# A recurrent stage whose 64-wide products are issued in four quarters of the array, with part of the weight splits on GpSimd

## The chip, the cores and the metric

The kernel runs on one core of one Trainium2 chip. The metric is device time in microseconds, the median of three executions. Engines are named as in the profile: PE is TensorE, PEld its weight loads, DVE VectorE, ACT ScalarE, POOL GpSimd, SP the queue that issues the weight DMAs.

## What is computed

One inference step of a one-layer hybrid decoder: RWKV-7 time mixing, a chunked spatial-gating MLP and memory cross-attention run side by side, are merged by gates, and a gated feed-forward follows. There are 256 prompt positions and 8 sample sequences of 8 positions, 320 columns in all. The part that matters here is the recurrence of the time mixing, for each of 16 heads of width 64:

```
def step(S, inp):
    r_t, w_t, k_t, v_t, av_t, bv_t = inp
    sa = jnp.einsum('bhvk,bhk->bhv', S, av_t)
    S = S * w_t[:, :, None, :] + sa[..., None] * bv_t[:, :, None, :] + v_t[..., None] * k_t[:, :, None, :]
    return S, jnp.einsum('bhvk,bhk->bhv', S, r_t)
...
bonus = jnp.sum(r_h * k_h * r_k.astype(f32), axis=-1, keepdims=True) * v_h
out = (yn + bonus.reshape(B, T, W)) * g
```

## The kernel before, in words

**Stages.** The program goes through memory keys and values, the in-projection, attention, the recurrent stage, the last branch, the out-projection and the feed-forward. In all of them TensorE multiplies weight tiles by 320 activation columns. Each float32 weight unit of 1 MB is brought in by SP (line 198), rounded by ScalarE to `hi` (`hi_unit`, line 211) and the remainder taken by VectorE as `lo` (`lo_unit`, line 218); the products hi×hi, hi×low and lo×hi stand in lines 246, 247 and 255 of `pe_group_steps`. Both `raw` and `hi`/`lo` have two buffers. A unit is split once the unit two before it is used up, and TensorE needs its `lo` at the third of its eight steps.

**The recurrent stage.** Eight rounds i, each for a pair of heads (one in partitions 0 to 63, one in 64 to 127). The recurrence is computed in chunks of 64 positions: four of the prompt (c = 0 to 3) and one for the sample group (c = 4). A round is a written-out order of small products, named in the table `PR`: the triangular factors A, B, Cb, Bk, Ck, transposes (beT, vT, kaT, alT), the squarings that invert the triangle (A2 to Q4 and RT), their application to z (Z0 to Z3), the states S0 to S3 one after another, S4 for the sample group, the correction X, and the output y. `heads` (line 1165) issues each chunk as two 64x64 matmuls, head 0 in rows and columns 0 to 63 of the array, head 1 in rows and columns 64 to 127. A float32 matmul is two records in the trace.

**The order on TensorE.** Between the small products stand six weight units of the branch and gate products, 48 steps of six 320-column matmuls. The table `STEPS` says how many of them `begin` issues ahead of which product, so that TensorE has work while another engine evacuates. A small product writes to a ring of three PSUM banks (4, 5, 7); it waits until the product three earlier is evacuated, and for the products that it reads. Bank 6 holds y and the gate product g. Banks 0 to 3 belong to the weight products.

**The others.** VectorE evacuates nearly all products (lines 906, 915, 930), in the order of `wkv_dve`, and between them takes the six `lo` splits (`weights_low(0)` to `(5)`), four branch sums (`add_branch`), and prepares the next pair: `prepare_logs`, whose last result "logs" lets ScalarE take the exponentials, `prepare_k`, `prepare_norm`, `prepare_al`, `prepare_ops`. ScalarE, in the order of `prepare_act`, takes the four transposes out, the tanhs, the exponentials, a square root, and the `hi` splits wherever the table `UNIT_END` puts them: the fourth comes after the exponentials and the root. GpSimd only issues DMAs: small weights, the sample states, the stores of the states, and once after round 3 the reload of `bh` and `bl`.

## Time and profile before

| | us |
|---|---|
| median of three runs | 2425.95 |
| lowest, highest | 2424.97, 2426.15 |
| span of the profiled execution | 2425.4 |
| recurrent stage in it, first to last small product | 551.1 to 1147.7 |

The profiled execution is known by its span alone, 0.55 us below the median of the runs. In the timeline a row is a run of equal instructions: start, duration from the first start to the last end, engine, line, operation, operands, count, and in brackets the engine's idle time ahead of it with what ended it. Matmuls overlap, so the pace of a group is read from the start of one row to the start of the next, not from the duration of one. `64*64 64x64` means rows and columns of the array in use, then the shape of the moving operand.

### The profile page before, as it was taken

The numbers are of one execution on the slowest core, as the hardware profiler recorded it, in microseconds if no ns is written. First come the engines' busy times: TensorE is split into PE (matmuls) and PEld (weight loads), VectorE is DVE, ScalarE is ACT, GpSimd is POOL, SyncE is SP. The second block draws the span as 40 slices with busy tenths as digits, with TensorE's granted clock in tenths as the row PEclk, the third lists the DMA queues.
The fourth block names the chain that finished last, engine by engine and source line by source line (L and its number), as shares of the span: only waits on it lengthen the run. The fifth ranks groups of instructions, "written<-read, shape, count | busy, mean of one in ns | idle before, by whom it ended". The sixth has DMA issues, their size and how long they took to land.

```text
span 2425.4 us, 48608 instructions
## 1 busy us (share of the span) xinstructions
PE 2375.4 (98%) x19598; PEld 2272.1 (94%) x19598; DVE 1467.3 (60%) x2060; ACT 893.6 (37%) x1038; POOL 130.5 (5%) x200
## 2 busy tenths in 40 slices
PE   8999999999999999999999998999999999999998
PEld 6899999898988888888999988999999999999998
DVE  5645444555677666776544446666666666566576
ACT  6433344343333333332434344333333333333334
POOL 3000001000000010000000011000000000000003
PEclk9999999999999999999999999999999999999999
DMA  7544486342333233322444632444444444444443
GB/s 266 192 155 152 152 292 238 103 140 84 96 99 95 92 126 100 97 87 93 143 149 151 201 121 88 157 155 138 156 156 142 152 154 140 143 159 148 156 139 109
DMA packets 282189, 346.67 MB, mean 143 GB/s; under 512 B 6957, under 2 KB 240733, under 8 KB 280907
## 3 DMA queue, kind: packets, MB, share of 16 engines
q1 hardware_dynamic: 272315, 308.44, 39.1%
q0 software_dynamic: 9712, 36.30, 4.6%
q8 instruction: 104, 1.70, 0.3%
q14 instruction: 26, 0.21, 0.0%
q10 hardware_dynamic: 32, 0.01, 0.0%
HBM read 333.83 MB, written 10.89 MB: 142 GB/s over the span
## 4 chain that ended last, share of the span: by engine, by line
PE 86%; DVE 8%; issue 3%; ACT 2%; DMA 1%; DVEq 0%; SPq 0%; ACTq 0%
PE bank L246 20%; PE bank L255 20%; PE bank L247 20%; PE bank L1165 5%; PE bank L227 4%; PE bank L228 4%; PE bank L229 4%; DVE work L906 1%; ACT hi L211 1%; DVE lo L218 1%; PE bank L1181 1%; PE bank L511 1%; DVE q L833 1%; PE bank L512 1%; PE bank L518 1%
## 5 line engine op out<-in xcount | busy, mean ns | idle before, releaser
L218 DVE TENSOR_TENSOR lo<-raw,hi 128x2048 fp32r<-128x2048 f32 x286 | 655.8, 2293 | 505.9 <-ACT hi L211 479.7
L246 PE MATMUL bank<-ah,hi 128*128 128x320 f32 x3200 | 958.1, 313 | 0.2 <-DVE al L532 0.2
L247 PE MATMUL bank<-al,hi 128*128 128x320 f32 x3200 | 945.8, 309 | 0.0
L211 ACT ACTIVATE hi<-raw 128x2048 fp32r<-128x2048 f32 x286 | 548.0, 1916 | 926.3 <-PE bank L255 678.6
L246 PEld LDWEIGHTS bank<-ah,hi 128*128 128x128 f32 x3200 | 600.8, 188 | 13.1 <-issue 9.8
L247 PEld LDWEIGHTS bank<-al,hi 128*128 128x128 f32 x3200 | 601.1, 188 | 0.4
L255 PE MATMUL bank<-ah,lo 128*128 128x320 f32 x3200 | 547.5, 311 | 0.0
L255 PEld LDWEIGHTS bank<-ah,lo 128*128 128x128 f32 x3200 | 487.2, 188 | 4.0 <-issue 0.8
L227 PE MATMUL bank<-bh,hi 128*128 128x320 f32 x704 | 218.7, 311 | 0.2 <-DVE work L2279 0.2
L229 PE MATMUL bank<-bh,lo 128*128 128x320 f32 x704 | 217.5, 309 | 0.0
L228 PE MATMUL bank<-bl,hi 128*128 128x320 f32 x704 | 217.5, 309 | 0.0
L1165 PE MATMUL bank<-work 64*64 64x64 f32 (+2 forms) x3680 | 166.0, 236 | 5.4 <-DVE work L906 4.3
L1165 PEld LDWEIGHTS bank<-work 64*64 64x64 f32 x3680 | 134.0, 134 | 35.8 <-issue 24.6
L227 PEld LDWEIGHTS bank<-bh,hi 128*128 128x128 f32 x704 | 132.2, 188 | 0.6 <-issue 0.6
L228 PEld LDWEIGHTS bank<-bl,hi 128*128 128x128 f32 x704 | 132.2, 188 | 0.0
L229 PEld LDWEIGHTS bank<-bh,lo 128*128 128x128 f32 x704 | 132.1, 188 | 0.0
L2279 DVE TENSOR_TENSOR work<-work,bank 128x320 f32<-128x320 f32 x176 | 85.6, 487 | 56.7 <-PE bank L229 47.1
L246 PE MATMUL bank<-bh,hi 128*128 128x320 f32 x384 | 118.0, 320 | 0.0
L2253 DVE SCALAR_TENSOR_TENSOR rw<-rw,prm 128x336 f32<-128x336 f32 x176 | 100.2, 569 | 22.2 <-DVE rw L2251 1.4
L247 PE MATMUL bank<-bl,hi 128*128 128x320 f32 x384 | 113.6, 309 | 0.0
L906 DVE TENSOR_TENSOR work<-work,bank 128x512 f32<-128x512 f32 (+3 forms) x56 | 28.9, 517 | 97.6 <-PE bank L1165 95.7
L246 PEld LDWEIGHTS bank<-bh,hi 128*128 128x128 f32 x384 | 72.1, 188 | 2.3
(372 smaller groups left out, 2036.2 us busy)
## 6 DMA issues: line engine op xcount, KB each, us to landing
raw<-in_w_in SPq DMA_DIRECT2D x98, 1024.0 KB, 5.2
raw<-in_w_up SPq DMA_DIRECT2D x88, 1024.0 KB, 5.1
raw<-in_w_down SPq DMA_DIRECT2D x44, 1024.0 KB, 5.1
raw<-in_w_branch SPq DMA_DIRECT2D x24, 1024.0 KB, 5.4
raw<-in_w_out SPq DMA_DIRECT2D x16, 1024.0 KB, 5.6
raw<-in_w_mem_k SPq DMA_DIRECT2D x8, 1024.0 KB, 5.6
raw<-in_w_mem_v SPq DMA_DIRECT2D x8, 1024.0 KB, 5.2
work<-in_cache_mem_k POOLq DMA_DIRECT2D x8, 1024.0 KB, 6.7
```

What stands on the lines that cost most here:

```text
L211: act.activation(hi[c % NS][:, :], raw[c % 2][:, :], ACT.Copy).then_inc(S("hi_done"), 1)
L218: dve.tensor_tensor(lo[c % NS][:, :], raw[c % 2][:, :], hi[c % NS][:, :], ALU.subtract)\
L227: pe.matmul(out, a_hi, b_hi, start=first, stop=False)
L228: pe.matmul(out, a_hi, b_lo, start=False, stop=False)
L229: return pe.matmul(out, a_lo, b_hi, start=False, stop=last)
L246: pe.matmul(out, w, xh[:, 8 * h + k, :], start=h + k == 0, stop=False)
L247: pe.matmul(out, w, xl[:, 8 * h + k, :], start=False, stop=False)
L255: last = pe.matmul(out, w, xh[:, 8 * h + k, :], start=False, stop=h == units - 1 and k == 7)
L906: vv.do(dve.tensor_tensor(o, a, b, op), sem)
L1165: last = pe.matmul(out[r, :], a[r, :], b[r, :], start=start and m == 0, stop=stop and m == len(pairs) - 1, **kw)
L2253: vv.do(dve.scalar_tensor_tensor(out=o, in0=x, scalar=w, in1=o, op0=ALU.mult, op1=ALU.add), "gate_conv" if j == 2 and q % 8 == 3 else None)
L2279: dve.tensor_tensor(f, f, bank[b][:, 0:T], ALU.add).then_inc(S(f"tile_out{b}"), 1)
```

## The change

Chunks 0 and 1 are now "turned": products that come from per-position operands are written to the other head's half of the partitions (`into_chunk`), and read back across (`out_of_chunk`). An upright product uses quarters (rows 0 to 63, columns 0 to 63) and (64 to 127, 64 to 127) of the array, a turned one the other two quarters, and the two kinds go to different banks. A with B, beT with Cb, Bk with Ck, vT with kaT, and the z, k and alpha terms of all states are issued as such alternating pairs, ten or eleven chunk products in a group; six of the ten are upright. `beCs` goes to bank 6, which thereby is a fourth bank. The states keep a local part (St, Ss) and are chained by one product each; S0 has no product of its own. Two chunks of y are issued among the matmuls of S4, bank 6 against the ring. X is parted into X1 and X. The three last `lo` splits of a round go from VectorE to GpSimd, ahead of its state stores. The product `bonus` comes first in the round and is copied out by ScalarE; VectorE multiplies it in SBUF later. Of the step table, S0 and X lose their steps, S1 to S3 have three each, and the four of Z2 go inside alT. `prepare_logs` is parted, and "logs" comes after the evacuation of St and Ss.

```diff
-        def lo_unit(dve, c, k=0, i=0, pk=None):
+        def lo_unit(dve, c, k=0, i=0, pk=None, in_turn=False):
             dve.wait_ge(S("hi_done"), lin(c + 1, k, i))
+            if in_turn:
+
+                dve.wait_ge(S("lo_done"), lin(c, k, i))
...
+        TURNED = (0, 1)
+        UPRIGHT = (2, 3, 4)
...
-        for _n in ["A", "bonus", "B", "beT", "Cb", "A2", "B2", "Bk", "vT", "RT1", "B4", "Ck", "kaT", "RT2", "s0t",
-                   "Q", "QT", "Z0", "Z0s", "Q2", "QT2", "XB", "Z1", "QT4", "alT", "Z2", "z", "za", "ssq", "Z3", "X4", "G",
-                   "S0", "S1", "S2", "S4", "S3", "X", "g", "mean", "trp", "var", "tr0", "tr1"]:
+        for _n in ["bonus", "ABt", "ABs", "beCt", "beCs", "A2", "B2", "BCt", "BCs", "RT1", "B4", "vkt", "vks", "RT2", "s0t",
+                   "Q", "QT", "Z0", "Z0s", "Q2", "QT2", "XB", "Z1", "QT4", "alT", "Z2", "z", "za", "ssq", "Z3", "X4", "St", "Ss",
+                   "S1", "X1", "S2", "S4", "S3", "X", "g", "mean", "trp", "var", "tr0", "tr1"]:
...
-            return bank[6] if name == "g" else bank[RING[PR[name] % 3]]
+            return bank[6] if name in ("g", "beCs") else bank[RING[PR[name] % 3]]
...
+                for h in (3, 4, 5):
+                    lo_unit(pool, U_BR[j // 4] - 24 * (j // 4) + h + 2, 6, j, in_turn=True)
...
+
+        def prepare_shifted(dve, vv, j):
             vv.do(dve.tensor_tensor(ldx, cum, ldx, ALU.subtract), "logs")
             vv.do(dve.tensor_scalar(av, av, 0.5, 0.5, ALU.mult, ALU.add))
...
-        STEPS = {"A": 8, "A2": 3, "RT1": 3, "RT2": 3, "Q": 3, "XB": 3, "Z2": 4, "Z3": 4, "S0": 2, "S1": 2, "S2": 2, "S3": 1, "X": 2,
+        STEPS = {"bonus": 8, "A2": 3, "RT1": 3, "RT2": 3, "Q": 3, "XB": 3, "alT": 4, "Z3": 4, "S1": 3, "S2": 3, "S3": 3,
                  "g": 5, "mean": 2, "var": 1}
-        Y_STEPS = 3
+        HELD = {"alT": 4, "g": 3}
...
+                for name, cs in (("ABt", TURNED), ("ABs", UPRIGHT)):
+                    k, states = 64 * len(cs), tuple(c for c in cs if c < NCK)
+                    ps(name)
+                    part(t_ad, name, 0, cs, m_ad)
+                    part(t_bd, name, k, cs, m_bd)
+                    part(t_bo, name, k, states, m_bo, "ring_out")
+                for name, cs in (("beCt", TURNED), ("beCs", UPRIGHT)):
+                    k = 64 * len(cs)
+                    ps(name)
+                    vv.do(dve.tensor_copy(zc3[:, cs[0]:cs[-1] + 1, 0:64], c3(pbank(name)[:, 0:k])))
+                    tt(zc3[:, cs[0]:cs[-1] + 1, 64:128], c3(pbank(name)[:, k:2 * k]), m_in[:, cs[0]:cs[-1] + 1, :], ALU.mult, "ring_out")
                 tt(c5(t_rt), c5(t_ad), bmid(m_id[:, :], NC), ALU.add)
                 plain(t_a2, "A2")
                 plain(t_b2, "B2")
-                masked(t_bk, "Bk", m_st)
+                for name, cs in (("BCt", TURNED), ("BCs", UPRIGHT)):
+                    ps(name)
+                    part(t_bk, name, 0, cs, m_st)
                 weights_low(0)
                 plus(t_rt, "RT1")
                 plain(t_bd, "B4")
-                masked(t_ck, "Ck", m_in)
                 plus(t_rt, "RT2")
+                dve.wait_ge(S("turned_out"), OUT0_A + N_OUT_A * i + OUT_A["bonus"] + 1)
+                tt(bon, bon, row_(i + 16), ALU.mult)
...
-                prepare_logs(dve, vv, i + 1)
                 ps("X4")
                 tt(t_x[:, TP:T], t_x[:, TP:T], pbank("X4")[:, 0:64], ALU.add, "ring_out")
-                ps("G")
-                tt(c3(step_), c3(pbank("G")[:, 0:192]), bmid(m_id[:, :], NCK - 1), ALU.add, "ring_out")
+                prepare_logs(dve, vv, i + 1)
+                ps("St")
+                tt(c3(st_all[:, 0:128]), c3(pbank("St")[:, 0:128]), bc(pend_p[:, 0:2], CH), ALU.mult)
+                tt(step_[:, 0:64], pbank("St")[:, 128:192], m_id[:, :], ALU.add, "ring_out")
+                ps("Ss")
+                tt(c3(st_all[:, 128:256]), c3(pbank("Ss")[:, 0:128]), bc(pend_p[:, 2:4], CH), ALU.mult)
+                tt(c3(step_[:, 64:192]), c3(pbank("Ss")[:, 128:256]), bmid(m_id[:, :], 2), ALU.add, "ring_out")
+                prepare_shifted(dve, vv, i + 1)
...
-                    vv.do(dve.tensor_scalar(st_[c], pbank(f"S{c}")[:, 0:64], pend_p[:, c:c + 1], None, ALU.mult), "ring_out")
-                state(0)
+                    vv.do(dve.scalar_tensor_tensor(out=st_[c], in0=pbank(f"S{c}")[:, 0:64], scalar=pend_p[:, c:c + 1],
+                                                   in1=st_[c], op0=ALU.mult, op1=ALU.add), "ring_out")
+
+                state(1)
+                ps("X1")
+                tt(t_x[:, 64:128], t_x[:, 64:128], pbank("X1")[:, 0:64], ALU.add, "ring_out")
                 prepare_k(dve, vv, i + 1)
-                state(1)
+                state(2)
                 branch(0, 0)
-                state(2)
-                weights_low(3)
                 ps("S4")
                 tt(sam, pbank("S4")[:, :].rearrange("p (b v) -> p b v", b=NB), s0t, ALU.add)
                 tt(sam, sam, bc(pend_s, HD), ALU.mult, "ring_out")
                 state(3)
+                ps("X")
+                tt(t_x[:, 128:TP], t_x[:, 128:TP], pbank("X")[:, 0:128], ALU.add, "ring_out")
                 branch(0, 1)
-                ps("X")
-                tt(t_x[:, 64:TP], t_x[:, 64:TP], pbank("X")[:, 0:192], ALU.add, "ring_out")
                 prepare_norm(dve, vv, i + 1)
-                weights_low(4)
                 prepare_al(dve, vv, i + 1)
...
-                weights_low(5)
...
-                for name, dst, n in (("vT", v_t, T), ("kaT", ka_t, T), ("s0t", qr[:, 896:1408], 512), ("alT", alp_t, 192)):
+                ps("bonus")
+                act.wait_ge(S("gated_out"), j)
+                aa.do(act.activation(bon, pbank("bonus")[:, 0:T], ACT.Copy), "turned_out")
+                for name, c, k in (("vkt", 0, 128), ("vks", 128, 192)):
+                    ps(name)
+                    o = pbank(name)
+                    aa.do(act.activation(v_t[:, c:c + k], o[:, 0:k], ACT.Copy))
+                    aa.do(act.activation(ka_t[:, c:c + k], o[:, k:2 * k], ACT.Copy), "turned_out")
...
+                def into_chunk(o, a, b, c):
+
+                    for h in range(2):
+                        last = pe.matmul(o[half(h ^ (c in TURNED)), :], a[half(h), :], b[half(h), :], start=True, stop=True)
...
+                    for h in range(2):
+                        r = half(h ^ (c in TURNED))
+                        last = pe.matmul(o[half(h), :], a[r, :], b[r, :], start=start, stop=stop, **kw)
...
+
...
+                    def one(o, a, b, c, n):
+                        return into_chunk(ch(o, n), ch(a, c), m_id if b is None else ch(b, c), c)
+
+                    one(s, a1, b1, 2, 0)
+                    one(t, a1, b1, 0, 0)
+                    one(s, a1, b1, 3, 1)
+                    one(t, a1, b1, 1, 1)
+                    one(s, a1, b1, 4, 2)
+                    one(t, a2, b2, 0, 2)
+                    one(s, a2, b2, 2, 3)
+                    end(one(t, a2, b2, 1, 3))
+                    one(s, a2, b2, 3, 4)
+                    end(one(s, a2, b2, 4, 5))
...
-                o = begin("A")
-                wait("ops_ready", i + 1)
...
                 o = begin("bonus")
                 wait("rk_ready", i + 1)
                 end(pe.matmul(o[:, 0:T], blk[:, :], rk, start=True, stop=True))
-                each("B", be, alp)
-                turned("beT", be)
-                each("Cb", be, rh)
-                each("A2", t_bd, t_ad, ("Cb",))
+                both("ABt", "ABs", alp, be, be, alp)
+                both("beCt", "beCs", be, None, be, rh)
+                each("A2", t_bd, t_ad, ("ABs",))
                 each("B2", t_ad, t_bd)
-                each("Bk", ka, alp)
-                wait("v_copied", i + 1)
-                turned("vT", v_)
+                both("BCt", "BCs", ka, alp, ka, rh)
                 each("RT1", t_b2, t_rt, ("B2",))
                 each("B4", t_a2, t_b2)
-                each("Ck", ka, rh)
-                turned("kaT", ka)
+                o_t, o = begin("vkt"), begin("vks", ahead=1)
+                wait("v_copied", i + 1)
+                into_chunk(ch(o, 0), ch(v_, 2), m_id, 2)
...
+                end(into_chunk(ch(o, 5), ch(ka, 4), m_id, 4))
                 each("RT2", t_bd, t_rt, ("B4",))
...
-                turned("alT", alp, range(1, NCK))
+                o = begin("alT")
+                into_chunk(ch(o, 1), ch(alp, 2), m_id, 2)
+                into_chunk(ch(o, 2), ch(alp, 3), m_id, 3).then_inc(S("al_upright"), 1)
+                for _ in range(HELD["alT"]):
+                    next(steps, None)
+                wait("al_upright", i + 1)
+                end(into_chunk(ch(o, 0), ch(alp, 1), m_id, 1))
                 apply("Z2", t_bd, range(NCK), "Z1")
...
+                o_t, o = begin("St", "Z3"), begin("Ss", ahead=1)
+                wait("turned_out", OUT0_A + N_OUT_A * i + 1 + OUT_A["alT"])
...
+                from_zb(ch(o, 0), 2)
+                from_zb(ch(o_t, 0), 0)
+                from_ka(ch(o, 0), 2)
+                from_ka(ch(o_t, 0), 0)
+                from_al(ch(o, 2), 2)
+                from_al(ch(o_t, 2), 1)
+                from_zb(ch(o, 1), 3)
+                from_zb(ch(o_t, 1), 1)
+                from_ka(ch(o, 1), 3)
+                end(from_ka(ch(o_t, 1), 1))
+                end(from_al(ch(o, 3), 3))
...
+                    o = begin(f"S{c}", f"S{c - 1}" if c > 1 else "St", *(["Ss"] if c == 2 else []))
+                    end(heads(o[:, 0:64], [(ch(step_, c - 1), st_[c - 1])]))
+
                 state(1)
+                o = begin("X1")
+                end(into_chunk(o[:, 0:64], ch(alp, 1), st_[0], 1))
                 state(2)
-                o = begin("S4")
+
...
+                o = begin("S4", "X1")
                 wait("sam_ready", i + 1)
-                end(heads(o[:, :], [(zb(NCK), sam.rearrange("p b v -> p (b v)")), (ch(ka_t, NCK), vtm.rearrange("p b v -> p (b v)"))]))
+                wait("gated_out", i + 1)
+                sam_, vtm_ = [x.rearrange("p b v -> p (b v)") for x in (sam, vtm)]
+                y_terms(0, 0, start=True)
+                heads(o[:, :], [(zb(NCK), sam_)], stop=False)
+                y_terms(0, 1)
+                y_terms(1, 0)
+                y_terms(1, 1)
+                end(heads(o[:, :], [(ch(ka_t, NCK), vtm_)], start=False))
                 state(3)
...
+                for c in (2, 3):
+                    last = into_chunk(ch(o, c - 2), ch(alp, c), st_[c - 1], c)
                 end(last)
-                for _ in range(Y_STEPS):
+                for _ in range(HELD["g"]):
                     next(steps, None)
                 wait("ring_out", OUT0 + N_OUT * i + 1 + OUT["X"])
-                wait("gated_out", i + 1)
...
+                for c in UPRIGHT:
+                    for m in range(2):
+                        y_terms(c, m)
+                for c in range(1, NCK):
+                    heads(ch(bank[6], c), [(st_[c - 1], ch(rh, c))], start=False, stop=False, skip_group_check=True)
...
```

## Rows read from the trace of the kernel before

**Rows 1.** The page: busy time of each engine, share of the span, instructions.

```profile
PE 2375.4 (98%) x19598; PEld 2272.1 (94%) x19598; DVE 1467.3 (60%) x2060; ACT 893.6 (37%) x1038; POOL 130.5 (5%) x200
```

**Rows 2.** Busy time by stretch: the whole recurrent stage, eight rounds.

```profile
551.00:1148.00 597.00, 587.15 (x7518) 526.71 (x7517) 397.18 (x617) 193.17 (x218) 39.72 (x70) 1.00 0.31 97
```

**Rows 3.** Timeline of TensorE, fifth round: start, length, line, operands, count.

```profile
851.56 1.34 PE L255 MATMUL bank<-ah,lo 128*128 128x320 f32 x8
852.74 0.31 PE L246 MATMUL bank<-ah,hi 128*128 128x320 f32 x1
...
868.55 1.96 PE L1165 MATMUL bank<-work 64*64 64x64 f32 x60
870.35 0.75 PE L1181 MATMUL bank<-m_id,work 64*64 64x64 f32 x20
871.03 0.42 PE L246 MATMUL bank<-ah,hi 128*128 128x320 f32 x1
...
873.86 0.80 PE L1165 MATMUL bank<-work 64*64 64x64 f32 x20
```

**Rows 4.** The same timeline, head of the round: A, bonus, B.

```profile
856.35 0.80 PE L1165 MATMUL bank<-work 64*64 64x64 f32 x20
857.08 0.81 PE L1207 MATMUL bank<-work,head_ones 128*128 128x320 f32 x2
857.81 0.80 PE L1165 MATMUL bank<-work 64*64 64x64 f32 x20
```

**Rows 5.** The same timeline: z and za, S4, and the 8-column matmuls of y.

```profile
891.62 0.53 PE L1239 MATMUL bank<-q 64*128 64x320 f32 x1
891.63 0.53 PE L1241 MATMUL bank<-q 64*128 64x320 f32 x1
...
906.85 1.89 PE L1165 MATMUL bank<-work 64*64 64x512 f32 x8
...
917.10 1.05 PE L1165 MATMUL bank<-work,q 64*64 64x8 f32 x32
918.08 0.71 PE L255 MATMUL bank<-bh,lo 128*128 128x320 f32 x3
```

**Rows 6.** Waits: TensorE's S0, VectorE's evacuations of RT1 and of y.

```profile
901.67 0.45 PE L1165 MATMUL bank<-work 64*64 64x64 f32 x8 [0.54 <-DVE work L906]
...
869.39 0.49 DVE L906 TENSOR_TENSOR work<-work,bank 128x320 f32<-128x320 f32 x1 [1.51 <-PE bank L1165]
...
919.66 0.49 DVE L989 COPY work<-bank 128x320 f32<-128x320 f32 x1
```

**Rows 7.** Timelines around the fourth split: ScalarE, VectorE, and TensorE's first use.

```profile
900.46 0.47 ACT L1047 ACTIVATE work<-work 128x320 f32<-128x320 f32 x1 [6.62 <-DVE work L821]
903.91 1.91 ACT L211 ACTIVATE hi<-raw 128x2048 fp32r<-128x2048 f32 x1
...
907.56 2.29 DVE L218 TENSOR_TENSOR lo<-raw,hi 128x2048 fp32r<-128x2048 f32 x1 [0.21 <-DVE q L970]
...
915.15 0.46 PE L255 MATMUL bank<-bh,lo 128*128 128x320 f32 x2
```

**Rows 8.** Groups of GpSimd: its tensor_tensor and its shortest memset.

```profile
L1937 POOL TENSOR_TENSOR work<-work,small 128x320 f32<-128x320 f32 x7 | 6.1, 867 | 108.6 <-ACT bank L1950 108.2
L791 POOL MEMSET rw<- 128x1 f32 x8 | 0.9, 118 | 0.0
```

**Rows 9.** Timelines where GpSimd and VectorE both read two tensors of SBUF or one.

```profile
10.94 2.29 DVE L218 TENSOR_TENSOR lo<-raw,hi 128x2048 fp32r<-128x2048 f32 x1 [1.17 <-ACT hi L211]
...
10.98 2.56 POOL L295 TENSOR_SCALAR_AFFINE_SELECT m_e<-m_e 64x8 f32<-64x8 f32 x2
...
2399.00 3.45 POOL L2386 TENSOR_SCALAR work<-work,prm 128x320 f32<-128x320 f32 x3 [3.09 <-ACT small L1851]
...
2399.24 0.63 DVE L1856 TENSOR_TENSOR small<-small 128x320 f32<-128x320 f32 x1
...
2400.31 0.75 DVE L1856 TENSOR_TENSOR small<-small 128x320 f32<-128x320 f32 x1
```

**Rows 10.** DMA issues of GpSimd's queue: the reload of one factor array.

```profile
bl<-sgu_parts POOLq DMA_DIRECT2D x1, 1280.0 KB, 10.7
```

More of the change, by code:

```diff
@@ L742, in hybrid_step @@
         for _n in PR:
-            if _n in ("vT", "kaT", "s0t", "alT", "tr0", "tr1"):
+            if _n in ("bonus", "vkt", "vks", "s0t", "alT", "tr0", "tr1"):
                 OUT_A[_n] = len(OUT_A)
@@ L783, in wkv_pool @@
             for j in range(KW):
[L785 removed]
+                pool.wait_ge(S("wkv_ps"), PS0 + NPR * j + PR["bonus"] + 1)
                 load_low(min(j + 1, KW - 1))
@@ L1129, in wait, with begin @@
                     pe.wait_ge(S(name), value)
-                def begin(name, *needs):
+                def begin(name, *needs, ahead=0):
                     p = PR[name]
-                    assert p == done[0], name
-                    for _ in range(STEPS.get(p, 0) - (Y_STEPS if name == "g" else 0)):
+                    assert p == done[0] + ahead, name
+                    for _ in range(STEPS.get(p, 0) - HELD.get(name, 0)):
                         next(steps, None)
@@ L1174, in each, with half, out_of_chunk, both @@
                     end(last)
-                def turned(name, src, chunks=range(NC)):
-                    o = begin(name)
-                    for n, c in enumerate(chunks):
-                        for h in range(2):
-                            r = slice(64 * h, 64 * h + 64)
-                            last = pe.matmul(o[r, 64 * n:64 * n + 64], src[r, 64 * c:64 * c + 64], m_id[r, :], start=True, stop=True)
-                    end(last)
+                def half(h):
+                    return slice(64 * h, 64 * h + 64)
+                def into_chunk(o, a, b, c):
+                    for h in range(2):
+                        last = pe.matmul(o[half(h ^ (c in TURNED)), :], a[half(h), :], b[half(h), :], start=True, stop=True)
+                    return last
+                def out_of_chunk(o, a, b, c, start=True, stop=True, **kw):
+                    for h in range(2):
+                        r = half(h ^ (c in TURNED))
+                        last = pe.matmul(o[half(h), :], a[r, :], b[r, :], start=start, stop=stop, **kw)
+                    return last
+                def both(turned, upright, a1, b1, a2, b2):
+                    t, s = begin(turned), begin(upright, ahead=1)
+                    if turned == "ABt":
+                        wait("ops_ready", i + 1)
+                    def one(o, a, b, c, n):
[10 more added lines that the diff above has]
+                    end(one(s, a2, b2, 4, 5))
                 def zb(c):
@@ L1197, in apply @@
                     end(last)
-                o = begin("A")
-                wait("ops_ready", i + 1)
-                for c in range(NC):
-                    s = slice(64 * c, 64 * c + 64)
-                    last = heads(o[:, s], [(alp[:, s], be[:, s])])
-                end(last)
                 o = begin("bonus")
```

68 lines of the change are left out of this document (33 added, 35 removed).

## The prediction

> **What bounds the kernel now.** I read the page first: TensorE is busy 98% of the span, the next engine, VectorE, 60% [rows 1]. The clock stays at full speed in the stretch that matters (the 1.00 ahead of the DMA share), where TensorE is busy 587 of 597 us [rows 2]. So nothing is gained by making another engine faster, and time goes only if TensorE's own queue gets shorter or its few waits go. That stretch is eight rounds of 74.6 us. In each, six weight units of 48 matmuls run at 0.147 us (eight from 851.56 to 852.74) [rows 3], together 42.3 us; some 32 us is small products, changes between the two kinds, and waits. Only the 32 us are touched, so 8 x 32 is the stock, and TensorE's timeline is the view to work from.
>
> **The pace of a small product.** Sixty records take 1.80 us, 868.55 to 870.35 [rows 3]: three products of five chunks, thus 0.12 us for a chunk (two heads, two records each). An eight-column matmul has the same pace: 32 records in 0.98 us, 0.031 each against 0.030 for 64 columns [rows 5]. So it is not the columns that set it, but the time in which one quarter takes weights and is free again. z and za, which use different row halves, start 0.01 us apart and run together [rows 5]; the two heads do the same. What no row shows is two matmuls in the *same* row half but different column halves, and on that the change stands. I take it that they overlap. A group of six upright and four turned chunks then lasts as long as its upright ones, 6 x 0.12, plus a little for imperfect alternation: 0.75 instead of 1.20 us.
>
> On that question the Trainium skill, TensorEngine Tiling (Array Packing), Key Properties, says that tiles load and multiply independently; no run so far shows it for one row half.
>
> **What TensorE loses, per round.**
> - Four pair groups (A+B, beT+Cb, Bk+Ck, vT+kaT): 4 x 0.45 = 1.80.
> - G and S0 to S3 were 3+2+3+3+3 = 14 chunk products; St/Ss take six slots for eleven, then one each for S1 to S3: 9. Saved 5 x 0.12 = 0.60.
> - Four chunk products of y (0.48) go beside S4, whose eight 512-column records last 1.89 [rows 5]: 0.48.
> - Changes of kind. Small to large: 0.73 from A's start to bonus, less 0.60 for its 20 records, 0.13 [rows 4]. Large back to small: 18 weight matmuls at 0.147 are 2.65, and 871.03 to 873.86 is 2.83: 0.18 [rows 3]. S0 and X lose their steps, two round trips: 0.62. Bonus no longer parts A from B: 0.31.
> - The wait of 0.54 ahead of S0 [rows 6], which sat behind the logs on VectorE; S1 has three steps (2.9 us) in front.
> - The wait at g: VectorE copies y out at 919.66, late because the fifth split stood in front; the copy and TensorE's wait on it are just in time. About 0.2.
>
> Sum 4.55. X with X1 has the same three chunk products, z, Z0 to Z3, Q's squarings and s0t are as they were: nothing.
>
> **What TensorE gets back.**
> - `both` opens two banks at once. BCs needs A2 evacuated. RT1, the same shape, starts at 868.55 and is evacuated at 869.88 [rows 3, 6]: 1.33 us, while A2 and B2 cover 1.20. Wake-up included, 0.2.
> - vkt/vks need RT1 evacuated; again B4 covers to 1.20. But VectorE now has four short masked evacuations (BCt, BCs) for one of 0.49 ahead of the first split, about 1.3 us more, and the idle 1.51 ahead of RT1's sum [rows 6] shrinks, since TensorE comes earlier as well. I take 0.4; bounds 0.1 and 1.2.
> - GpSimd's fourth split. ScalarE's fourth `hi` begins at 903.91, since the exponentials begin at 900.46 after "logs"; it ends at 905.82. VectorE took the split 907.56 to 909.85, and TensorE's first use is at 915.15 [rows 7]. That window of 9.3 us shrinks by what TensorE saves before it (4.55, less 0.2 that lie behind it, less 0.6 of waits: 3.8), while `hi` hardly moves: "logs" now follows four more evacuations, which eat what Z3's earlier end gives. I count 0.4 later. Left: 5.1 us.
>  GpSimd's tensor_tensor takes 0.867 us for 320 columns; with a fixed part of 0.118, its shortest operation, 2048 columns take 4.9 [rows 8]. Without a fixed part 5.55; below, no quicker than VectorE's 2.29. I take 4.9. Then the two engines' interplay: GpSimd stands still while VectorE runs an instruction with two SBUF operands (a tiny select, one of two, lasts through the 2.29 us split beside it), and such an instruction of VectorE begun inside a GpSimd one takes 0.63 to 0.75 instead of 0.49 [rows 9]. Two such (S4's second step, the branch sum) lie in the window: 1.1 us. So 4.9 + 1.1 - 5.1 = 0.9 us of wait at the third step of the sixth unit; bounds 0 and 1.6.
>  The fifth and sixth splits have more than 8 us until their use: nothing. They leave VectorE 3 x 2.29 freer, which is cover for y and for the next round's first masks.
> - GpSimd's queue: state stores and gate load wait for the sixth split, about 4 us later, used far on. The reload of bh and bl, once, lands 10.7 us after issue [rows 10]; its slack shrinks to about nothing. Bounds 0 and 2 us in all; I take 0.
> - ScalarE: bonus out, and four short copies for two, beside AB and RT2. VectorE: ten more instructions with the fixed part of each, in its idle 40%: nothing.
>
> Given back: 1.5. Net 4.55 - 1.5 = 3.05 us per round, **24.4 us in eight**. From the span of 2425.4 that is 2401.0; the median of the runs is 0.55 higher, so **2401.5**.
>
> By a figure of the Trainium skill, GPSIMD Engine Reference, Elementwise — side-by-side cycle accounting, the 2048-column tensor_tensor takes 4.5 us; with it the sum would be 2398. The trace's 320-column row does not tell 4.5 from 4.9.
>
> **Rivals.**
> 1. *The quarters of one row half take turns*, the change does not do what it says. For it: the pace is independent of columns [rows 5], so it may be weight loading, perhaps one load at a time per row half. Against: two row halves have no such limit. Lost: 1.80, 0.60, 0.48. Left 1.67 of gains; TensorE comes 2.9 later to the sixth unit, so GpSimd's wait is gone, 0.6 given back: 1.07 x 8 = 8.6, **2417**.
> 2. *A floor on starts.* The forecast needs 40 starts in 0.75 us, 0.019 each; today's pace is 0.030 [rows 3]. Halfway, at 0.025, 40 records take 1.0: 4 x 0.25 + 0.3 (St/Ss) less, and GpSimd's wait shrinks by as much as it can, 0.9: about 0.4 to 1.3 less per round, **2408**. The rows have starts 0.01 apart, but never more than two in 0.06 us.
>  The Trainium skill, TensorE: Matmul & The Clock Gate, Wait — 56ns, not 53.3ns?, states that start-to-start is never below about 25 ns; z and za's 0.01 us speaks against it as an absolute floor.
> 3. *Slower: GpSimd holds VectorE off.* If an instruction of VectorE with two SBUF operands waits for the end of a split in progress, the fourth and fifth splits (2 x 4.9) push the chain of branch sum, norm and copy of y, against which 2 x 2.29 is freed: 5.2 us of wait at g, for 3.05 gained: +2.1 x 8 = 17, **2443**. It decides once the hold at g passes 3 us. Against: the 0.63 and 0.75 inside GpSimd operations of 1.15 us (3.45 for three) [rows 9]; those had one tensor operand on GpSimd, a split has two.
>  The Trainium skill, SBUF — State Buffer, Who interferes with whom, calls the shared port pair an exclusive lock; by rows 9 VectorE is stretched, not stopped.
> 4. *Each change of column half drains the row half*, at 0.13 [rows 4] as for a change of kind: eight in each of the four groups and ten in St/Ss, 42 per round, 5.5 us on top of rival 1: +4.4 x 8, **2461**.
>
> **How the numbers follow.** Forecast 0.62, rival 1 0.14, rival 2 0.10, rival 3 0.08, rival 4 0.06. The range takes the forecast with its bounds (no GpSimd wait, pure 6 x 0.12 groups: 11 us less, 2390) and rivals 1 and 2, to 2419; 3 and 4 are left out. Rivals 1 and 2 are still faster; a measurement of this kernel tells about 0.2%, 4.9 us, from nothing. Faster 0.84, same 0.03 (rival 1 with a longer split), slower 0.13.
>
> **What would show it.** The 20+20 records of A and B in 0.75 us, with four starts in each 0.06; about 1.2 means rival 1, 1.0 rival 2, over 1.5 rival 4. Changes of kind as before. A TensorE wait of about 0.9 at the sixth unit's `lo`, released by POOL, and 0.2 and 0.4 ahead of BC and vk; S0's wait gone; GpSimd splits of 5 to 6 us. VectorE's two-operand instructions beside them at 0.6 to 0.8, not 4. A wait at g would mean rival 3. I am wrong altogether if the stage's small products save their 4.5 us and the rounds don't get shorter, or the stage keeps 597 us.

## The result and the profile after

The changed kernel takes 2447.93 us (median of 4 runs, 2446.87 to 2449.02) where the kernel before takes 2425.49: ratio 1.0093, 95% interval 1.0081 to 1.0105. It is slower; the prediction was 2401.5 and faster. The profiled execution has a span of 2446.4 us.

The page and one stretch of the windows, first. The stretch is the recurrent stage, and of its columns busy us are TensorE, its weight loads, VectorE, ScalarE and GpSimd, then the granted clock, the DMA share and GB/s.

```profile
PE 2358.3 (96%) x19598; PEld 2258.9 (92%) x19598; DVE 1494.5 (61%) x2116; ACT 899.8 (37%) x1062; POOL 241.5 (10%) x224
...
PE 79%; DVE 14%; issue 3%; ACT 2%; DMA 1%; DVEq 0%; SPq 0%; ACTq 0%
...
L221 POOL TENSOR_TENSOR lo<-raw,hi 128x2048 fp32r<-128x2048 f32 x24 | 113.7, 4738 | 367.7 <-ACT hi L211 366.6
```

```profile
551.00:1180.00 629.00, 581.90 (x7580) 524.27 (x7579) 433.74 (x693) 203.14 (x246) 148.26 (x93) 0.97 0.30 94
```

TensorE is no longer full: 96% and not 98% [rows 1], and in the stage it idles 47 us of 629 where it idled 10 of 597 [rows 2]. VectorE holds 14% of the chain that ended last, 8% before. VectorE gave 24 splits away, 55 us of work, and is yet busier over the span, 1494.5 against 1467.3 us [rows 1]. The clock over the stage is 0.97, not 1.00.

The length of a round comes from the state transposes, which stand once in each: the last of the eighth starts 554.9 us after the first of the first; less the 0.8 between the first and last of one round, over seven, that is 79.16 us a round. The kernel before has 536.5, thus 76.53.

```profile
L1390 PE MATMUL bank<-ident,work x64: 272/272/273, 622.2 to 1177.1; 128*64 128x128 f32 x64
```

So a round is 2.6 us longer, 21 us in eight, which is all that the two profiled spans differ by (2446.4 and 2425.4) and nearly all of the 22.4 between the medians. Where TensorE waits (us in total, times, longest):

```profile
PE bank L1383 <- DVE work L1013: 35.8, 8, 4.5
...
PE bank L1213 <- DVE work L918: 3.0, 8, 0.7
PE bank L1213 <- ACT work L1057: 2.9, 7, 0.4
```

L1383 is the gate product ("g"), L1013 VectorE's copy of y. TensorE stands there 4.5 us in every round. Why the copy comes late is in VectorE's timeline of the fifth round (start, length):

```profile
916.50 0.49 DVE L1886 TENSOR_TENSOR mix<-mix,small 128x320 f32 x1 [0.18 <-DVE small L1882]
917.11 0.69 DVE L918 TENSOR_TENSOR work<-bank,q 128x512 f32<-128x512 f32 x1
917.83 4.30 DVE L918 TENSOR_TENSOR work<-work,q 128x512 f32<-128x512 f32 x1
922.26 0.28 DVE L994 SCALAR_TENSOR_TENSOR q<-bank,q 128x64 f32<-128x64 f32 x1
...
922.98 0.49 DVE L1882 SCALAR_TENSOR_TENSOR small<-small,bank 128x320 f32<-128x320 f32 x1
923.64 3.27 DVE L1886 TENSOR_TENSOR mix<-mix,small 128x320 f32 x1 [0.17 <-DVE small L1882]
926.94 2.15 DVE L844 RECIPROCAL q<-q 128x320 f32<-128x320 f32 x1
...
931.04 0.49 DVE L1013 COPY work<-bank 128x320 f32<-128x320 f32 x1
...
943.01 2.15 DVE L1033 RECIPROCAL work<-work 128x320 f32<-128x320 f32 x1
945.20 2.62 DVE L918 TENSOR_TENSOR work<-work 128x320 f32<-128x320 f32 x1
```

and in GpSimd's of the same time:

```profile
916.97 9.59 POOL L221 TENSOR_TENSOR lo<-raw,hi 128x2048 fp32r<-128x2048 f32 x2 [30.11 <-ACT hi L211]
942.74 4.74 POOL L221 TENSOR_TENSOR lo<-raw,hi 128x2048 fp32r<-128x2048 f32 x1 [16.18 <-ACT hi L211]
```

Lay the two beside each other. The first split takes 4.62 of the 9.59 us and ends at 921.59; the scaling of the stepped states (both operands in SBUF) started at 917.83 and ends 0.5 us later, 4.30 us for what takes 0.69 in its twin of the same size (917.11), whose first operand lies in PSUM. The second split ends at 926.56, the mix sum at 926.91: 3.27 us for 0.49. The third ends at 947.48, the product of y and its reciprocal root at 947.82: 2.62 us. Other instructions keep their lengths beside the same splits: those with one operand in PSUM (0.28 at 922.26, 0.49 at 922.98) and the reciprocal at 943.01 with its 2.15. It is not a slowing: each held instruction ends 0.34 to 0.54 us after the split does, somewhat less than one length of its own.

Behind the wait, a second loss (TensorE's timeline, fifth round, and two windows of it):

```profile
926.80 0.31 PE L250 MATMUL bank<-bl,hi 128*128 128x320 f32 x1
931.58 1.43 PE L1383 MATMUL bank<-q 128*128 128x320 f32 x2 [4.47 <-DVE work L1013]
...
933.35 0.47 PE L249 MATMUL bank<-bh,hi 128*128 128x320 f32 x1
933.62 0.47 PE L250 MATMUL bank<-bl,hi 128*128 128x320 f32 x1
933.88 0.47 PE L249 MATMUL bank<-bh,hi 128*128 128x320 f32 x1
...
941.29 0.31 PE L250 MATMUL bank<-al,hi 128*128 128x320 f32 x1
941.44 0.31 PE L249 MATMUL bank<-ah,hi 128*128 128x320 f32 x1
```

```profile
931.00:935.00 4.00, 3.42 (x11) 3.02 (x12) 2.92 (x8) 0.00 (x0) 0.00 (x0) 0.50 0.11 37
...
939.00:943.00 4.00, 4.00 (x30) 3.90 (x29) 3.45 (x7) 2.73 (x3) 0.26 (x1) 1.00 0.02 4
```

After 4.47 us without work the granted clock is 0.50, the lower level (1.2 GHz); products follow each other in 0.27 us, later again in 0.147. All eight rounds have it: the granted clock of the 8 us ahead of the transposes is 0.59 to 0.79, in five of them 0.79, so that the fifth, shown here, is one of the worst.

The part that the change was built on, the quarters, does work:

```profile
867.33 0.91 PE L1213 MATMUL bank<-work 64*64 64x64 f32 x40
...
872.34 1.38 PE L1196 MATMUL bank<-work 64*64 64x64 f32 x40
873.83 0.91 PE L1213 MATMUL bank<-work 64*64 64x64 f32 x40
874.67 1.15 PE L258 MATMUL bank<-ah,lo 128*128 128x320 f32 x6
```

Forty records (ten chunk products) on one diagonal (L1196) take 1.38 us; forty on four quarters (L1213) 0.91, and the next kind starts 0.84 us after the first of them: 0.021 us from start to start.

### The profile page after: what moved, and what is told of

It is laid out like the page before. It is cut to its first block, busy times and chain, and to the rows that moved or that the text cites. A ratio compares the mean times of both kernels' runs of the same rounds, so it can differ in the third digit from the quotient of the medians.

```text
span 2446.4 us, 48843 instructions
## 1 busy us (share of the span) xinstructions
PE 2358.3 (96%) x19598; PEld 2258.9 (92%) x19598; DVE 1494.5 (61%) x2116; ACT 899.8 (37%) x1062; POOL 241.5 (10%) x224
## 4 chain that ended last, share of the span: by engine, by line
PE 79%; DVE 14%; issue 3%; ACT 2%; DMA 1%; DVEq 0%; SPq 0%; ACTq 0%
PE bank L249 19%; PE bank L250 19%; PE bank L258 18%; DVE work L918 4%; PE bank L230 4%; PE bank L232 4%; PE bank L231 4%; PE bank L1196 3%; DVE mix L1886 1%; ACT hi L211 1%; PE bank L1213 1%; DVE lo L221 1%; PE bank L514 1%; DVE work L1033 1%; DVE q L844 1%
## 5 line engine op out<-in xcount | busy, mean ns | idle before, releaser
L221 DVE TENSOR_TENSOR lo<-raw,hi 128x2048 fp32r<-128x2048 f32 x262 | 600.6, 2293 | 507.3 <-ACT hi L211 495.0
L230 PE MATMUL bank<-bh,hi 128*128 128x320 f32 x704 | 218.7, 311 | 0.2 <-DVE work L2378 0.2
L231 PE MATMUL bank<-bl,hi 128*128 128x320 f32 x704 | 217.5, 309 | 0.0
L221 POOL TENSOR_TENSOR lo<-raw,hi 128x2048 fp32r<-128x2048 f32 x24 | 113.7, 4738 | 367.7 <-ACT hi L211 366.6
L230 PEld LDWEIGHTS bank<-bh,hi 128*128 128x128 f32 x704 | 132.2, 188 | 0.6 <-issue 0.6
L249 PE MATMUL bank<-bh,hi 128*128 128x320 f32 x384 | 126.2, 341 | 0.3 <-ACT hi L211 0.3
L250 PE MATMUL bank<-bl,hi 128*128 128x320 f32 x384 | 119.7, 323 | 0.0
L2485 POOL TENSOR_SCALAR work<-work,prm 128x320 f32<-128x320 f32 x16 | 18.6, 1161 | 907.4 <-ACT small L1950 907.0
L1196 PE MATMUL bank<-work 64*64 64x64 f32 (+2 forms) x2208 | 105.2, 244 | 0.9
L1196 PEld LDWEIGHTS bank<-work 64*64 64x64 f32 x2208 | 83.5, 134 | 13.9 <-issue 9.9
```

What stands on the lines that cost most here:

```text
L221: dve.tensor_tensor(lo[c % NS][:, :], raw[c % 2][:, :], hi[c % NS][:, :], ALU.subtract)\
L230: pe.matmul(out, a_hi, b_hi, start=first, stop=False)
L231: pe.matmul(out, a_hi, b_lo, start=False, stop=False)
L249: pe.matmul(out, w, xh[:, 8 * h + k, :], start=h + k == 0, stop=False)
L250: pe.matmul(out, w, xl[:, 8 * h + k, :], start=False, stop=False)
L1196: last = pe.matmul(out[r, :], a[r, :], b[r, :], start=start and m == 0, stop=stop and m == len(pairs) - 1, **kw)
```

## The experiments

All times are beside the kernel before on the same chip. A round's length is worked out from the transposes as above. "The change" below is the changed kernel, whose 2447.9 us stands against 2425.5.

**All six splits on VectorE.** GpSimd's loop goes; `weights_low(3)`, `(4)`, `(5)` come back.

```diff
-                for h in (3, 4, 5):
-                    lo_unit(pool, ... h + 2, 6, j, in_turn=True)
+                weights_low(3)    # ahead of S4's evacuation
+                weights_low(4)    # ahead of prepare_al
+                weights_low(5)    # end of the round
```

> The changed kernel with all six weight splits of a pair back on VectorE (at the places where the kernel before had the last three), GpSimd given none; quarters, bonus path and fourth bank kept. Theory (a VectorE instruction with two SBUF operands that comes up during a GpSimd split waits for that split's end): no VectorE instruction of the stage takes over 2.4 us, the scaling of the stepped states is back at 0.7 us and the mix sum at 0.5 us; VectorE's chain is 3 x 2.29 = 6.9 us longer per round of which most lies in its waits, so some wait at the gate product of up to 2.8 us is left; a round 75.9 us, the time 2448 - 8 x 3.0 = 2424 us (2412 to 2432). Rival (VectorE's tail is too long in itself, the order of its work is at fault and not the holds): putting 6.9 us more on VectorE makes the wait at the gate product longer than 4.5 us, a round over 79 us and the time over 2448 us. Rival (the quarters lose what they were to save): the round stays at 78 us or more whatever the splits do, 2440 to 2450 us.

2425.64 us, ratio 0.9996 (0.9986 to 1.0005), a round 76.3 us. The scaling is back at 0.69 us, the mix sum at 0.49:

```profile
906.82 0.69 DVE L916 TENSOR_TENSOR work<-work,q 128x512 f32<-128x512 f32 x1
...
909.17 0.49 DVE L1887 TENSOR_TENSOR mix<-mix,small 128x320 f32 x1 [0.17 <-DVE small L1883]
...
PE bank L1384 <- DVE work L1013: 24.2, 8, 3.2
```

Putting 6.9 us a round of work *onto* VectorE makes y's copy earlier and the kernel 22 us faster. That leaves the holds. A wait of 3.0 us at g remains without any hold: TensorE now comes there earlier, and VectorE's copy of y, with all six splits and in this order, doesn't. So the kernel is as fast as the one before, and no gain of the quarters is seen yet.

**Only the splits moved, in the kernel before.**

```diff
-                weights_low(3)
-                weights_low(4)
-                weights_low(5)
+                for h in (3, 4, 5):
+                    lo_unit(pool, U_BR[j // 4] - 24 * (j // 4) + h + 2, 6, j, in_turn=True)
```

> The kernel before with one thing of the change only: the last three weight splits of a pair on GpSimd, at the place where the change has them. Theory (holds): VectorE sheds 6.9 us of work per round, and yet its two-operand instructions beside the splits (scaling of the stepped states, mix sum) take 3 to 5 us instead of 0.7 and 0.5; y's copy and so the gate product come later, TensorE waits there 2 us or more and its clock halves behind it; slower than before, 2430 to 2455 us. Rival (GpSimd's splits are harmless, the quarters or the new order of the products do it): equal to before or faster by up to 0.5 us a round, 2421 to 2427 us.

2435.45 us, ratio 1.0036 (1.0021 to 1.0050), a round 77.5 us. Without one quarter crossed, the move alone loses. Other instructions are caught, for the same cause; the scaling here 1.87 us, and the product behind the reciprocal:

```profile
912.45 0.69 DVE L911 TENSOR_TENSOR work<-bank,q 128x512 f32<-128x512 f32 x1 [1.43 <-PE bank L1167]
913.18 1.87 DVE L911 TENSOR_TENSOR work<-work,q 128x512 f32<-128x512 f32 x1
...
919.33 3.54 DVE L839 TENSOR_TENSOR rw<-rw,q 128x320 f32<-128x320 f32 x1
...
909.62 4.87 POOL L221 TENSOR_TENSOR lo<-raw,hi 128x2048 fp32r<-128x2048 f32 x1 [28.35 <-ACT hi L211]
917.96 4.56 POOL L221 TENSOR_TENSOR lo<-raw,hi 128x2048 fp32r<-128x2048 f32 x1 [3.47 <-ACT hi L211]
```

917.96 + 4.56 = 922.52, and L839 ends at 922.87, again a short length behind. TensorE waits 1.1 us at g in every round; I had expected 2 or more. The sum on VectorE gives it: the holds cost 1.18 and 3.05 us, the two splits gone give 4.58, but of these 1.43 go into waiting for S4's products (the bracket), a time that the old split had filled. That leaves y's copy 1.1 us later.

**Splits in four pieces**, the same columns.

```diff
-            dve.tensor_tensor(lo[c % NS][:, :], raw[c % 2][:, :], hi[c % NS][:, :], ALU.subtract)
+            for p in range(0, 2048, 2048 // pieces):
+                s = slice(p, p + 2048 // pieces)
+                last = dve.tensor_tensor(lo[c % NS][:, s], raw[c % 2][:, s], hi[c % NS][:, s], ALU.subtract)
```

> The changed kernel with each GpSimd split cut into 4 pieces of 512 columns; the same columns in the same order, only with an instruction's end every 1.3 us. Theory (a two-operand VectorE instruction waits for the end of the GpSimd instruction under way): no stretch of VectorE is over 1.3 us beyond its own time, the wait at the gate product falls from 4.5 to 1.5 us or less, a round 76.5 us, the time 2448 - 8 x 2.4 = 2429 us (2422 to 2436). Rival (the two engines share the port all the time, so that VectorE is slowed for as long as GpSimd works, not until an instruction ends): the stretches keep their length (4.3 and 3.3 us) and the time stays at 2445 to 2452 us.

2417.18 us, ratio 0.9966 (0.9954 to 0.9979), a round 75.2 us: 31 us less than the change, faster than before, and 5 us below my range.

```profile
901.13 0.97 DVE L920 TENSOR_TENSOR work<-work,q 128x512 f32<-128x512 f32 x1
...
904.46 1.65 DVE L1888 TENSOR_TENSOR mix<-mix,small 128x320 f32 x1 [0.17 <-DVE small L1884]
...
908.86 1.47 DVE L848 TENSOR_TENSOR rw<-rw 128x320 f32<-128x320 f32 x1
...
900.26 11.18 POOL L223 TENSOR_TENSOR lo<-raw,hi 128x512 fp32r<-128x512 f32 x8 [30.13 <-ACT hi L211]
```

GpSimd works longer than before (11.18 us for two splits, not 9.59) and VectorE is held less: 1.2 us at most. Sharing in proportion to GpSimd's busy time is ruled out; what counts is the length of the instruction under way. The wait at g is 2.2 us at most.

**TensorE's wait filled** with products whose result is overwritten.

```diff
                 o = begin("g")
+                for _ in range(8):
+                    pe.matmul(pbank("mean")[:, 0:T], blk[:, :], m_in..., start=True, stop=True)
                 wait("y_out", i + 1)
```

> The changed kernel with 8 extra products of 128x320 fp32 (8 x 0.53 = 4.3 us, results overwritten) put on TensorE into its wait of 4.5 us for y's copy; nothing else changes. Theory (part of the loss is the clock that halves behind the wait): the copy of y comes at the same time, the wait shrinks to a few tenths, the products behind it pace at 0.147 us and not at 0.267, and each round is shorter by about 1.6 us: 2448 - 13 = 2435 us (2430 to 2440), still slower than before because the wait itself stays. Rival (the halved clock costs nothing, as VectorE's chain sets the round there): same as the changed kernel, 2446 to 2450 us. If the products don't fit into the wait, up to 2452 us.

2436.29 us, ratio 1.0039 (1.0025 to 1.0053): 11.6 us less than the change by doing more. Work added to TensorE, no work taken away, and the products behind run at full clock:

```profile
920.41 4.47 PE L1382 MATMUL bank<-m_in,head_ones 128*128 128x320 f32 x16
925.05 0.81 PE L1385 MATMUL bank<-q 128*128 128x320 f32 x2 [0.18 <-DVE work L1013]
927.45 0.70 PE L1387 MATMUL bank<-work,head_ones 128*128 128x320 f32 x2
```

From g's start to the mean's is 2.40 us, in the change's fifth round, one of the worst, 4.44. Over all rounds the clock is 11.6 / 8, about 1.5 us of a round's loss; the wait itself stays.

**All chunks on one diagonal**, else as the first experiment.

```diff
+        CROSSED = ()
-                    ... o[half(h ^ (c in TURNED)), :] ...
+                    ... o[half(h ^ (c in CROSSED)), :] ...
```

> All six splits on VectorE as in a1_all_on_dve, and the paired products of all chunks in the same two quarters of the array (no crossing); order, banks, evacuations unchanged. What differs from a1_all_on_dve is the value of the four quarters alone. Theory (the quarters overlap as forecast: 40 products of a group in 0.85 us instead of about 1.3, four such groups and the state groups): 1.4 us a round slower on TensorE if its products set the round, 2426 + 11 = 2437 us; where a wait for VectorE of 3 us stands at the end of the same round it swallows part of it, so 2428 to 2440 us. Rival (the quarters bring nothing): 2424 to 2427 us.

```profile
871.99 1.38 PE L1215 MATMUL bank<-work 64*64 64x64 f32 x40
```

The group that took 0.91 us on four quarters takes 1.38. 2441.73 us, ratio 1.0066 (1.0053 to 1.0080), above my range by 2 us; a round 78.4 us: 2.1 more than with the quarters, 16 us in all, though the wait at g absorbs 0.8 (17.7 us in eight, not 24.2). So the quarters are worth some 2.9 us of TensorE's time a round. Before this run I expected 1.4; the prediction's three terms for them, 1.80, 0.60 and 0.48, come to 2.88. That they meet so closely is in part luck: at 0.36 us a group of 40 records the four groups give 1.4, not 1.80, and what makes up the rest wasn't separated.

**VectorE's order.** First the copy of y ahead of the two steps of `prepare_al`, with the splits in four pieces.

```diff
-                prepare_al(dve, vv, i + 1)
                 dve.wait_ge(S("y_ps"), i + 1)
                 vv.do(dve.tensor_copy(y_, bank[6][:, 0:T]), "y_out")
+                prepare_al(dve, vv, i + 1)
```

> The changed kernel with the GpSimd splits in 4 pieces of 512, and VectorE's copy of y put ahead of the two steps (decayed alpha and its copy) that stood before it. In the kernel with the pieces alone y was copied at 912.5 us in the fifth round, TensorE had come to the gate product at 910.4, and y's products are over by about 909; behind the reciprocal and the two products that follow it VectorE is free at 910.3 us. Theory (what is left there is the order of VectorE's work plus the holds that fall on it): the copy comes 1.5 us earlier or more, the wait at the gate product falls from 2.2 us to under 0.8, a round 73.8 us, the time 2417 - 11 = 2406 us (2400 to 2413). Rival (VectorE is the bound over the whole round and the wait only moves to the mean and variance products behind): 2414 to 2419 us.

2412.40 us, ratio 0.9943 (0.9930 to 0.9957), a round 74.7 us. The wait at g is all but gone (1.9 us in 4 rounds), and half of the gain went into a new one, at the variance product (1.8 us a round): between theory and rival. One hold here is of another kind, a copy from SBUF to SBUF with a single operand, which takes 0.20 us in the kernels without GpSimd splits:

```profile
912.06 1.16 DVE L854 COPY q<-work 128x64 f32<-128x64 f32 x1
```

Then the copy of y first with all six splits on VectorE. The first of two kernels has the fifth split behind `prepare_rest`.

> The changed kernel with all six splits on VectorE, the fifth of them behind the three copies that follow the copy of y, and the copy of y ahead of the decayed alpha. No GpSimd split, so no hold. In the kernel with all six on VectorE y was copied at 916.6 us and TensorE had come there at 913.5. Theory (VectorE's order sets the wait): copy of y 2.3 + 0.7 = 3.0 us earlier, the wait at the gate product under 0.5 us; but the split now stands ahead of the products behind the mean, so that the variance product waits about 1.5 us longer: a round 75.3 us, 2426 - 8 = 2418 us (2410 to 2424). Rival (VectorE, with all six, is full: the wait only moves): 2423 to 2428 us.

2427.56 us, ratio 1.0005 (0.9996 to 1.0014), a round 76.6: the split stands ahead of the square and the wait at the variance is 3.5 us, longer than the one removed at g. I had put 1.5 us on it; the number is the rival's.

The second has the fifth split behind the evacuation of the variance; "the kernel before in this call" in its text is the one just shown.

> As the kernel before in this call, but the fifth split behind the evacuation of the variance, where TensorE waits for nothing of VectorE until the next round's operands. Theory (order of VectorE's work): both waits gone, the round at 74.5 us, 2426 - 14 = 2412 us (2403 to 2420), faster than the kernel before. Rival (VectorE is full with all six splits): the wait moves to the start of the round (operands ready 2.3 us later), 2422 to 2430 us.

2420.03 us, ratio 0.9976 (0.9967 to 0.9985), a round 75.6, at the edge of the range: 1.2 us left at the variance, 1.3 at the next round's Bk+Ck group, and a wait new at the weight products, for a split on VectorE (2.9 us in all). Both theory and rival have a share.

**The tail.** The third gate product and mix sum, 1.2 us, behind the square, ahead of whose wait they stood.

```diff
-                branch(1, 0)
                 ps("g")
 ...
                 tt(ysq, ym, ym, ALU.mult, "ym_sq")
+                branch(1, 0)
```

> g1_pieces4_y_first (GpSimd splits in 4 pieces, copy of y first), and the third gate product with its mix sum (1.17 us on VectorE) moved from ahead of the gate evacuation to behind the square of y less its mean. In g1 the one wait left at the end of a round is that of the variance product, 2.0 us, for that square. Theory (order of VectorE's tail): the square comes 1.2 us and a gap of 0.2 us earlier, the wait falls to about 0.6 us; a round 1.4 us shorter, 2412 - 11 = 2401 us (2396 to 2407). Rival (VectorE is full and its work just comes late for the next round): 2410 to 2414 us.

2405.29 us, ratio 0.9915 (0.9901 to 0.9928), a round 73.9 us: the fastest, 42.6 us below the change and 20.6 below the kernel before. Of the waits of 4.5 us none is left:

```profile
PE bank L1399 <- DVE work L920: 3.9, 8, 0.7
...
PE bank L1392 <- DVE q L1027: 3.5, 8, 0.4
...
PE bank L1215 <- DVE work L920: 3.0, 8, 0.7
```

> h1_pieces4_tail with 8 pieces of 256 columns for each GpSimd split. Theory (a hold lasts to the end of the piece under way): no VectorE instruction is over 0.7 us longer than alone, but there are more ends at which the two engines change places, and each piece has its own start cost, so a split takes longer (6 us rather than 5.3) and TensorE waits for one at the fourth or fifth unit of weights: between 3 us less and 3 us more than h1, 2398 to 2404 us. Rival (hold length does not follow the piece): VectorE's stretches stay at up to 1.3 us.

2408.86 us, ratio 0.9932 (0.9919 to 0.9946), a round 74.3, and above my range of 2398 to 2404. Holds are shorter (the mix sum 0.84 us), though more instructions are held, the SBUF copy with 0.61 us among them, and GpSimd's splits longer: a piece of 256 columns 0.831 us, thus 6.6 a split, one of 512 1.440, 5.8, a whole split 4.74. TensorE now waits for a split:

```profile
PE bank L260 <- POOL lo L223: 6.8, 8, 1.0
```

The best cut lies between the two costs; four was better than eight, and two wasn't tried.

> g3_dve_late4 (all six splits on VectorE, copy of y first, fifth split behind the variance) with the same move of the third gate product and mix sum. Theory (VectorE's work of a round is the bound once all six splits are on it): the wait at the variance of 1.2 us goes, that at the next round's first operands grows in its place from 1.3 us; 2416 to 2421 us, no more than 0.5 us a round gained. Rival (order only): 2420 - 9 = 2411 us.

2420.85 us, ratio 0.9981 (0.9972 to 0.9990), a round 75.8, no gain on the 2420.03 without the move. The wait at the variance goes from 9.8 us in all to 1.7, and that for a split on VectorE grows from 2.9 to 8.1:

```profile
PE bank L258 <- DVE lo L221: 8.1, 9, 1.3
```

With all six splits VectorE is full around the end of a round; against this order the help of GpSimd is worth 15 us, once its instructions are short.

> h1_pieces4_tail with whole GpSimd splits of 2048 columns as in the change: only the two moves in VectorE's order (copy of y ahead of the decayed alpha, third gate product and mix sum behind the square). It tells how much of the gain of h1 is the order's and how much the pieces'. Theory (the holds by whole splits make the wait, the order can mend only what stands behind them): VectorE's scaling of the stepped states and its mix sum or the products behind the reciprocal still take 3 to 5 us, TensorE waits 3 to 4 us at the gate product and its clock halves behind, 2435 to 2446 us. Rival (the order was at fault, the pieces add little): 2405 to 2415 us.

2453.12 us, ratio 1.0110 (1.0093 to 1.0127), a round 79.7: 48 us more than the same order with pieces, and a miss upwards of my 2446. The scaling takes 4.30 us, the mix sum 3.26, as in the change; the wait at g is 3.6 us and the third hold 2.60. New is a wait for ScalarE's copy of the bonus, which itself waits for the end of the round on VectorE:

```profile
PE bank L1383 <- DVE work L1012: 28.9, 8, 3.6
...
PE bank L1213 <- ACT work L1057: 7.3, 7, 1.1
```

The move put 1.2 us ahead of VectorE's last steps, where the third hold stands, and TensorE paid 0.6 a round more there and 0.4 at the transposes, while g saved 0.9. That is 0.1 of the 0.6 us by which the round is longer than the change's; the other 0.5 isn't accounted for.

## Why the prediction was wrong

The mechanism that decided was **rival 3**, GpSimd holds VectorE off, with its 2443 us for 2447.9, at a chance of 0.08. Its number is near by two misses that partly cancel: it had 5.2 us of wait at g for 4.5 measured, and nothing for the clock. Step by step:

1. *The bound and the view*: right for the kernel before, and the reason for looking too little at the other queues. TensorE had 2% to spare, so I summed TensorE's gains, and took y's copy as just in time. A copy that is just in time has no slack, and everything ahead of it on VectorE is on the path. A round is also 76.5 us and not 74.6: the stretch of 597 us [rows 2] ends ahead of the last round's tail. The small products' share was thus some 34 us, not 32, which no term hangs on.
2. *The quarters overlap*: right. A group of 40 records lasts 0.84 us, not 0.75: 0.4 us a round less saved. Rivals 1 (1.2), 2 (1.0) and 4 (over 1.5) fall; against the same order on one diagonal the quarters are worth 2.9 us of TensorE.
3. *The fourth split is late by 0.9 us*: no such wait. In the fifth round the split ends at 921.59 and TensorE first uses it at 922.35. A split takes 4.74 us, near the 4.9 taken from the 320-column row [rows 8], and the 1.1 us for standing still beside VectorE didn't come: it was VectorE that stood still.
 By the Trainium skill, GPSIMD Engine Reference, Elementwise — side-by-side cycle accounting, a float32 tensor_tensor of 2048 columns takes GpSimd 4.5 us; the whole splits shown here took 4.56 to 4.87.
4. *The interplay*: **the step that failed.** I took 0.63 to 0.75 us for a two-operand instruction begun inside a GpSimd one [rows 9] and put 1.1 us a round on it, on the fourth split's side. It measured 4.30, 3.27 and 2.62 us, together 8.5 us of standing still where I had given VectorE 6.9 us of relief. Ahead of y's copy it is 3.61 + 2.78 = 6.4 us held for 4.6 relieved. Without holds and without relief the copy is 3.1 us behind TensorE (all six splits on VectorE); 3.1 - 4.6 + 6.4 gives 4.9, an estimate, for the 4.5 measured. By the same sum the relief alone would have brought it in time, as forecast. The row that I generalized from had a GpSimd operation with *one* tensor operand; I wrote that down as a caveat and kept the number. The other row of the same group, the select that lasts through VectorE's split, showed a full standing still, and I read it for GpSimd only. Why the operation with one operand let VectorE through in 0.63 to 0.75 us is open: no run varied it.
 The Trainium skill, SBUF — State Buffer, Who interferes with whom, states that a VectorE instruction with two SBUF inputs contends with a GpSimd instruction that reads SBUF, and calls the shared pair "an exclusive lock". I set that below a row that did not have the same operands. The runs agree with that wherever GpSimd's instruction is a split; the instructions of 0.63 and 0.75 us begin and end inside GpSimd instructions of 1.15 [rows 9], which doesn't fit a lock for the whole instruction.
5. *The clock*: not in the sum at all. Even rival 3 priced only the wait; a wait of 4.5 us costs another 1.5 us in products at the lower clock (the filled wait).
6. *Waits at BC and vk*: 0.2 and 0.4 forecast. At vk it is 3.0 us in eight rounds, 0.4 each; at BC only the weight loads pause, for 0.21 us in the fifth round. New and not forecast are the wait for ScalarE's bonus copy, 0.4 us a round, and 0.2 ahead of y's last products.

The account of a round: forecast -3.05, measured +2.6, so 5.7 us to explain. The wait at g is 4.5, the clock 1.5, the groups 0.4, the bonus 0.4, and the fourth split's wait that didn't come -0.9: 5.9. All but the last are measured, and the sum closes within 0.2. The gain that I forecast was there: with the holds cut short and VectorE's tail in order, the rounds are 2.6 us shorter than before, for 3.05 forecast; that kernel also has VectorE's order changed, which I haven't tried in the kernel before.

## What to carry to other kernels

Before work is moved to GpSimd, list for each of its long instructions the VectorE instructions with two operands in SBUF, and the copies within SBUF, that can start inside it, price each at the whole rest of that instruction, and see whether VectorE's output is on the path behind them; the relief of a moved instruction is smaller than the holds that it brings as soon as two or three fall in. If the move is worth it, cut GpSimd's work into pieces of about a microsecond, at the price of a longer total. And a wait on TensorE of several microseconds costs more than its length: read the granted clock behind it.

## What the hardware showed that I had not expected

A hold ends with GpSimd's *instruction* and not with its work: the same columns in four instructions hold VectorE for 1.2 us at most and not for 3.6. Instructions with one operand in PSUM pass untouched beside a split (0.28, 0.49, 0.69 us), so which operand sits where decides who is held; but a copy from SBUF to SBUF was held too (1.16 us for 0.20), while the reciprocal, also with one operand in SBUF, was not (2.15 us). Records of matmuls on four quarters follow each other in 0.021 us on average; on one diagonal it was 0.030 [rows 3]. And eight useless products, 4.5 us of TensorE's time, put into a wait of 4.5 us, made a kernel 11.6 us faster.
